# mLSTM scores two chunks ahead, states kept as the next chunk sees them, and the late adaLN rows in the GLA

## Chip, cores and metric

One Trainium2 chip, 8 cores. Four batches are each given to two cores; the second core of a pair works on the flipped sequence. The metric is the device time of one launch in microseconds, that of the slowest core.

## The reference

One block over 4096 latent tokens and 256 context tokens of width 1024, for a batch of 4. From a condition vector c, `mod = silu(c) @ w_ada + b_ada` gives six rows of 1024 (shift, scale and gate of the mixer, shift, scale and gate of the feed-forward layer). This product is what is called adaLN below; its chunks 0 and 1 modulate the first normalization, chunks 2 to 5 are first needed after both mixers. The tokens are normalized, modulated and projected, then go through two bidirectional linear-attention scans in chunks: a gated one (GLA) in row order, and an mLSTM in column order:

```python
w_intra = exp(log_intra - m_q[..., None]) * einsum('bhld,bhmd->bhlm', qc, kc)
w_inter = exp(log_inter - m_q)
num = einsum('bhlm,bhmv->bhlv', w_intra, vc) + w_inter[..., None] * einsum('bhld,bhdv->bhlv', qc, c)
den = sum(w_intra, axis=-1) + w_inter * einsum('bhld,bhd->bhl', qc, nv)
h = num / maximum(abs(den), exp(-m_q))[..., None]
c_new = decay * c + einsum('bhl,bhld,bhlv->bhdv', w_key, kc, vc)
n_new = decay * nv + einsum('bhl,bhld->bhd', w_key, kc)
```

The two directions are summed; each head's output is normalized and multiplied by a gate. Then follow a projection per branch, branch gates, the output projection, a gated residual, a SwiGLU layer with its own adaLN rows and a last normalization.

## The kernel before, in words

Each core owns 2048 latent tokens (16 tiles of 128) but scans all 34 tiles of its batch (2 of context, 32 latent). The program is a row of stages with a join of all engines between them: adaLN chunks 0 and 1; GLA pass 1 and pass 2; mLSTM pass 1 and pass 2; the tail (branch gates and projections, feed-forward layer). In each stage every engine has its own instruction stream, written out by hand in Python loops (`on_sp`, `on_pool`, `on_pe`, `on_act`, `on_dve`); the order of that code is the order of the work, and semaphores order it across engines. PSUM has eight banks; a stage takes them in turn from a ring (`R1`, `R2`), and a product waits until what its bank last held has been read.

GLA pass 1 goes through 34 tiles: two of context, then the latent tiles from the end. The first 18 (i < 18) update the state of one direction only; the core's own 16 (i >= 18) also keep what pass 2 needs. For each tile: SP loads x (L255), VectorE modulates it (L643, two tiles ahead), GpSimd adds the shift and so makes u (L322), SP transposes u by DMA (L262) and stores it (L263); TensorE makes the low-rank gate (L381), decays (L391), K and, for own tiles, Q (`projT`, L398), values (L405), transposed keys (`tpose`, L414) and the state product (`kv`, L425). `kv` of tile i-1 stands ahead of K's projection of tile i. VectorE scans the decays (L654), scales K and Q (L669, L675), updates the state (L692) and copies values (L713). For own tiles GpSimd writes the scaled state out (`states`, L360). GpSimd also starts one DMA per tile for i < 24 that casts a block of the branch weights (L326).

mLSTM pass 1 makes keys, queries and values for 17 chunks of 256 tokens and scans backward; a state is scaled by GpSimd with `mid` (L1006) and stored for each chunk. Pass 2 goes through the core's 16 chunks L in the forward direction. TensorE's order in a chunk is `outs(L)` (L1207 to L1213: query times state and weights times values for both directions, and the denominators), `kv2(L)` (L1226, L1232), `scores(L+1)` (L1175) with transposed keys (L1120), `adaln(L+1)` (L1244: a 1x256 part of adaLN chunks 2 to 5, 8 f32 products in two halves of w_ada) and `gate(L+1)` (L1187). VectorE: `ratio` (L1457 to L1461), `cupd2` (state update, L1470 to L1475), `hsum` (L1484), `masks(L+1)` (weights wT = scores times me, L1442 and L1445, and scaled keys, L1401), `adaln` (L1507, L1510), `youts` (L1492, L1498). ScalarE: scaled copies of the forward output (L1331), squares (L1340), a square root (L1342), then `gates2(L+1)` (sigmoids, L1323). GpSimd: `weights(L+1)` (me, L1027), the gate times a norm row (L1040), `state(L+1)` (Cfb, the scaled state in bf16, L1016 and L1017). SP loads tokens, states and w_ada blocks (`load_ada`, L911 to L920, the first ones late in pass 1), and stores adaLN rows (`store_ada`, L927) and y (L987).

## Time and profile before

| | us |
|---|---|
| median of 3 runs (lowest to highest) | 1947.5 (1944.24 to 1953.16) |
| the profiled execution | 1963.18 |
| its span on the slowest core, core 7 | 1962.1 |
| spans of the 8 cores | 1904.1 to 1962.1 |
| GLA pass 1, from its first product (96.8) to pass 2's (487.3) | 390.5 |
| GLA pass 2, to 630.5 | 143.2 |
| mLSTM pass 1, to 956.9 | 326.4 |
| mLSTM pass 2, to 1202.8 | 245.9 |
| tail, to the end of the span | 759.3 |

Busy shares of the span: TensorE 87%, its weight loads 54%, VectorE 47%, ScalarE 37%, GpSimd 28%. Times are microseconds from the start of the span. PE is TensorE, DVE VectorE, ACT ScalarE, POOL GpSimd, SP the queue engine that starts most DMAs. A row of the timeline gives the start, the length, engine, line, operation, result and operands with their shapes, how many instructions are drawn together (x4), and in brackets the idle time of that engine before it with what ended it. PEclk is the granted TensorE clock as a share of the full one.

### The profile page before, as it was taken

The page shows a single profiled execution, that of the slowest core. Times are in us where ns is not written, and L with a number is a line of the kernel's source. Part 1 is how long each engine was busy: PE and PEld are TensorE (multiplying, and loading weights), DVE is VectorE, ACT ScalarE, POOL GpSimd, SP SyncE. Part 2 cuts the span into 40 slices and gives each one's busy share as a digit, 9 for nine tenths or more (in the row PEclk, how much of TensorE's full clock was granted, in tenths as well). Part 3 has the DMA queues.
Part 4 walks back from the last instruction along what each step waited for, and adds up shares of the span by engine and source line. Part 5 has one row for each costly group of instructions (what it writes and reads, how often), then busy time and mean ns, then how long its engine had stood idle before and what let it go on. Part 6 is the DMA issues. An engine that isn't in the chain of part 4 may idle for free. (4 is left out here: it accounts for less than half of the span.)

```text
span 1962.1 us, 37101 instructions; the slowest of 8 cores (1904.1 to 1962.1 us)
## 1 busy us (share of the span) xinstructions
PE 1698.5 (87%) x12470; PEld 1063.1 (54%) x12470; DVE 918.1 (47%) x1773; ACT 724.5 (37%) x1577; POOL 541.7 (28%) x581
## 2 busy tenths in 40 slices
PE   8388888886786757699899986999998999999998
PEld 3166566665544534466455545887883444444443
DVE  1255567774554634467466762445444232221313
ACT  0155556662665423345355543222322121121211
POOL 4122235444776201143566651010101000000000
PEclk9679999998998978899999998999999999999999
DMA  9656666548696999998856665655469230110201
GB/s 248 108 122 137 148 145 189 172 152 198 178 209 146 94 119 117 114 173 155 191 145 175 170 167 159 160 157 143 137 173 288 76 108 1 54 55 1 87 1 64
DMA packets 272769, 266.53 MB, mean 136 GB/s; under 512 B 181059, under 2 KB 205671, under 8 KB 271848
## 3 DMA queue, kind: packets, MB, share of 16 engines
q1 hardware_dynamic: 257224, 223.55, 45.4%
q0 software_dynamic: 15360, 40.61, 15.7%
q8 instruction: 104, 1.70, 0.4%
q14 instruction: 81, 0.66, 0.1%
HBM read 198.42 MB, written 89.95 MB: 147 GB/s over the span
## 5 line engine op out<-in xcount | busy, mean ns | idle before, releaser
L1775 PE MATMUL ps<-sb_u2T,sb_big 128*128 128x512 bf16 x768 | 166.4, 379 | 0.0
L1892 DVE TENSOR_TENSOR sb_ws<-sb_ws,ps 128x512 bf16<-128x512 f32 x88 | 60.3, 688 | 214.9 <-PE ps L1775 213.1
L322 POOL TENSOR_TENSOR sb_u<-sb_xt,sb_big 128x1024 bf16<-128x1024 f32 x34 | 80.0, 2354 | 266.9 <-DVE sb_xt L643 266.9
L1820 ACT ACTIVATE sb_ws<-ps 128x512 f32<-128x512 f32 x88 | 52.2, 598 | 220.1 <-PE ps L1775 217.5
L1112 PE MATMUL ps<-sb_big,sb_uc 128*128 128x512 bf16 x544 | 126.6, 389 | 7.3 <-DVE sb_macc L1378 6.7
L1729 PE MATMUL ps<-sb_uT,sb_big 128*128 128x256 bf16 x1024 | 115.3, 276 | 16.9 <-PEq L78 15.8
L1775 PEld LDWEIGHTS ps<-sb_u2T,sb_big 128*128 128x128 bf16 x768 | 75.2, 98 | 90.6
L1006 POOL TENSOR_SCALAR sb_cbo<-sb_mC,sb_mmid 128x256 bf16<-128x256 f32 x64 | 57.9, 914 | 232.8 <-DMA cb_scr<-sb_cbo 142.6
L1094 PE MATMUL ps<-sb_uc,sb_big 128*128 128x258 bf16 x544 | 70.9, 291 | 56.5 <-DMA sb_uc<-u_scr 46.6
L1786 PE MATMUL ps<-sb_wb,sb_ws 128*128 128x512 bf16 x512 | 115.7, 379 | 4.4 <-DVE sb_ws L1892 4.4
L1729 PEld LDWEIGHTS ps<-sb_uT,sb_big 128*128 128x128 bf16 x1024 | 101.2, 99 | 31.1 <-issue 17.2
L1918 POOL TENSOR_TENSOR sb_ws<-sb_ws 128x1024 bf16<-128x1024 f32 x16 | 37.6, 2349 | 285.2 <-DVE sb_ws L1856 285.2
L1775 PE MATMUL ps<-sb_u2T,sb_wfa 128*128 128x512 bf16 x448 | 98.0, 379 | 7.0 <-DVE sb_ws L1845 4.1
L654 DVE TENSOR_TENSOR_SCAN sb_X<-sb_am,sb_spx 128x516 f32<-128x516 f32 x52 | 64.0, 1232 | 71.7 <-ACT sb_spx L553 70.8
L1112 PEld LDWEIGHTS ps<-sb_big,sb_uc 128*128 128x128 bf16 x544 | 52.9, 100 | 73.8 <-issue 19.9
L1094 PEld LDWEIGHTS ps<-sb_uc,sb_big 128*128 128x128 bf16 x544 | 55.6, 104 | 68.4 <-issue 57.1
L1376 DVE SCALAR_TENSOR_TENSOR sb_macc<-ps,sb_vpp,sb_macc 128x256 f32<-128x256 f32 (+1 forms) x132 | 54.9, 416 | 67.9 <-ACT sb_macc L1287 55.4
L1786 PEld LDWEIGHTS ps<-sb_wb,sb_ws 128*128 128x128 bf16 x512 | 49.8, 98 | 65.8 <-issue 6.3
L1775 PEld LDWEIGHTS ps<-sb_u2T,sb_wfa 128*128 128x128 bf16 x448 | 43.5, 98 | 60.8 <-issue 8.8
L1864 DVE TENSOR_TENSOR sb_ws<-ps,sb_ws 128x512 f32<-128x512 f32 x32 | 22.1, 692 | 113.6 <-PE ps L1729 113.6
L551 ACT ACTIVATE sb_spx<-ps 128x512 f32<-128x512 f32 x52 | 30.8, 592 | 117.2 <-PE ps L391 117.2
L1795 ACT ACTIVATE sb_ws<-sb_ws 128x1024 f32<-128x1024 f32 x16 | 16.9, 1059 | 154.0 <-DVE sb_ws L1848 148.2
(249 smaller groups left out, 3702.6 us busy)
## 6 DMA issues: line engine op xcount, KB each, us to landing
sb_xs<-x SPq DMA_DIRECT2D x32, 512.0 KB, 4.6
wfi_bf<-w_ffn_in POOLq DMA_DIRECT2D x16, 704.0 KB, 22.3
sb_awa<-w_ada SPq DMA_DIRECT2D x22, 512.0 KB, 5.1
sb_big<-w_in POOLq DMA_DIRECT2D x40, 256.0 KB, 11.8
u_scr<-sb_u SPq DMA_DIRECT2D x34, 256.0 KB, 4.9
sb_wa<-w_ada SPq DMA_DIRECT2D x16, 512.0 KB, 21.4
st_scr<-sb_stash SPq DMA_DIRECT2D x16, 512.0 KB, 3.9
sb_xt<-st_scr SPq DMA_DIRECT2D x16, 512.0 KB, 3.7
```

Of the source, the lines that this page charges most:

```text
L322: pool.tensor_tensor(out=u[i % 3][:], in0=xt[i % 2][:], in1=SH[c_], op=ALU.add).then_inc(s["u"], 1)
L654: dve.tensor_tensor_scan(out=flat(X[d]), data0=flat(am), data1=flat(spx[d]), initial=0.0, op0=ALU.mult, op1=ALU.add).then_inc(s["X"], 1)
L1006: pool.tensor_scalar(out=cbo[j % 2][:, h, :], in0=C[1][:, h, :], scalar1=mid[:, cc, 4 + h:5 + h], scalar2=None, op0=ALU.mult)
L1094: mm = pe.matmul(pb[:, 0:258], lhsT=wm[:, kc, K0 + h * 128:K0 + h * 128 + 128], rhs=u[:, kc, 15:273], start=(kc == 0), stop=(kc == 7))
L1112: mm = pe.matmul(pb[:, :], lhsT=u[:, kc, 16 + 128 * t:144 + 128 * t], rhs=wm[:, kc, V0 + half * 512:V0 + half * 512 + 512], start=(kc == 0 ...
L1376: dve.scalar_tensor_tensor(out=a_, in0=x0, scalar=cwf(w, 0), in1=a_, op0=ALU.mult, op1=ALU.add).then_inc(s["tap1"], 1)
L1729: mm = pe.matmul(pb[:, cc * 256:(cc + 1) * 256], lhsT=w_[:, kc, c + cc * 128:c + cc * 128 + 128], rhs=rhs[:, kc, :], start=(kc == 0), stop ...
L1775: mm = pe.matmul(pb[:, :], lhsT=w_[:, kc, c:c + 128], rhs=u2T[q % 2][:, kc, :], start=(kc == 0), stop=(kc == 7))
L1786: mm = pe.matmul(pb[:, :], lhsT=hT[:, f, t * 128:(t + 1) * 128], rhs=wfo_of(f)[:, half * 512:(half + 1) * 512], start=(f == 0), stop=(f == ...
L1820: act.activation(out=sa[n % 2], in_=ps[bk["fa"][n]][:, :], func=AF.Silu).then_inc(s["sa"], 1)
L1892: dve.tensor_tensor(out=hT[:, f, :], in0=sa[n % 2], in1=ps[bk["fb"][n]][:, :], op=ALU.mult).then_inc(s["hT"], 1)
L1918: pool.tensor_tensor(out=u2[i % 2], in0=xt, in1=SH2, op=ALU.add).then_inc(s["u2"], 1)
```

## The change

Four things are done together.

1. adaLN chunks 2 to 5 leave mLSTM pass 2. They are made in GLA pass 1: VectorE takes the even, GpSimd the odd blocks of 128 rows of w_ada (16 each, 128x1024 f32, 512 KB a load), multiplies each by its column of silu(c) and adds it up over four blocks; TensorE sums over the partitions with a row of ones (i = 7, 11, 15, 19); VectorE adds the bias rows. VectorE's part of tile i stands ahead of the modulate of tile i+2, GpSimd's right behind u of tile i, both for i = 2 to 17. The even blocks are loaded by SP, two of them ahead of the first x, the odd ones by GpSimd's own queue. The casts of branch weights move from i < 24 to i >= 10.
2. In GLA pass 1, TensorE's `kv(i-1)` stands behind K's projection of tile i in place of ahead of it.
3. The mLSTM states are kept as the next chunk sees them: the decay is put together from the totals of two neighbouring chunks (five small additions in place of one), the scaled keys take it in, `mid` and its two exponentials go, and GpSimd's four scalings of 128x256 become one copy of 128x1024, in pass 1 and in pass 2.
4. In mLSTM pass 2 scores and masks run two chunks ahead of the outputs (wT has two buffers). TensorE's order becomes outs(L), kv2(L), gate(L+1), scores(L+2); ScalarE's sigmoids come ahead of the squares; GpSimd's order becomes weights(L+2), state(L+1), gate(L+1).

The core of the diff:

```diff
+            def ada_src(m, odd):
+                kc, c = 2 * (m % 4) + odd, (2 + m // 4) * D
+                return wada_d[kc * 128:(kc + 1) * 128, c:c + D]
+            def load_ada_dve(m):
+                if m >= 2:
+                    sp.wait_ge(s_amD, m - 1)
+                sp.dma_start(out=awD[m % 2], in_=ada_src(m, 0)).then_inc(s_awD[m % 2], 16)
...
             def on_sp():
+                load_ada_dve(0)
+                load_ada_dve(1)
                 for i in range(NI + 6):
...
+                    if 4 <= i - 2 < 18:
+                        load_ada_dve(i - 4)
+                    ada_rows(i)
...
+            def load_ada_pool(m):
+                pool.dma_start(out=awP[m % 2], in_=ada_src(m, 1)).then_inc(s_awP[m % 2], 16)
+            def ada_pool(m):
+                a, kc = m // 4, 2 * (m % 4) + 1
+                pool.wait_ge(s_awP[m % 2], 16 * (m // 2 + 1))
+                if m % 4 == 0:
+                    if a >= 2:
+                        pool.wait_ge(s_ad, 2 * (a - 1))
+                    pool.tensor_scalar(out=accP[a % 2], in0=awP[m % 2], scalar1=sccs[:, kc, 0:1], scalar2=None, op0=ALU.mult).then_inc(s_amP, 1)
+                    pool.wait_ge(s_amP, m + 1)
+                else:
+                    pool.wait_ge(s_amP, m)
+                    pool.tensor_scalar(out=atmp, in0=awP[m % 2], scalar1=sccs[:, kc, 0:1], scalar2=None, op0=ALU.mult).then_inc(s_at, 1)
+                    pool.wait_ge(s_at, m - a)
+                    pool.tensor_tensor(out=accP[a % 2], in0=accP[a % 2], in1=atmp, op=ALU.add).then_inc(s_amP, 1)
+                if m + 2 < 16:
+                    load_ada_pool(m + 2)
             def on_pool():
+                load_ada_pool(0)
+                load_ada_pool(1)
...
                     pool.tensor_tensor(out=u[i % 3][:], in0=xt[i % 2][:], in1=SH[c_], op=ALU.add).then_inc(s["u"], 1)
-                    if i < 24:
-                        n, kc = i // 8, i % 8
+                    if 2 <= i < 18:
+                        ada_pool(i - 2)
+                    if i >= 10:
+                        n, kc = (i - 10) // 8, (i - 10) % 8
                         pool.dma_start(out=wbr_bf[n, kc * 128:(kc + 1) * 128, :], in_=(wbg_d, wbm_d, wo_d)[n][kc * 128:(kc + 1) * 128, :]).then_inc(s_wc, 16)
...
+                def ada_total(a):
+                    pe.wait_ge(s_amD, 4 * (a + 1))
+                    pe.wait_ge(s_amP, 4 * (a + 1))
+                    for half in range(2):
+                        pb = bank(R1, (s_ae, 2 * a + half + 1))
+                        hs_ = slice(half * 512, half * 512 + 512)
+                        pe.matmul(pb[0:1, :], lhsT=ones[:, 0:1], rhs=accD[a % 2][:, hs_], start=True, stop=False)
+                        pe.matmul(pb[0:1, :], lhsT=ones[:, 0:1], rhs=accP[a % 2][:, hs_], start=False, stop=True).then_inc(s_ad, 1)
...
+                    projT(i, 512, (s["kd"], zn(i + 1))).then_inc(s["k"], 1)
                     if i:
                         for n in upd_of(i - 1):
                             kv(n)
-                    projT(i, 512, (s["kd"], zn(i + 1))).then_inc(s["k"], 1)
...
+                    if i in (7, 11, 15, 19):
+                        ada_total((i - 7) // 4)
                     values(i)
...
+                def ada_dve(m):
+                    a, kc = m // 4, 2 * (m % 4)
+                    dve.wait_ge(s_awD[m % 2], 16 * (m // 2 + 1))
...
+                        dve.scalar_tensor_tensor(out=accD[a % 2], in0=awD[m % 2], scalar=sccs[:, kc, 0:1], in1=accD[a % 2], op0=ALU.mult, op1=ALU.add).then_inc(s_amD, 1)
...
+                    if 2 <= i < 18:
+                        ada_dve(i - 2)
                     if i + 2 < NI:
                         modulate(i + 2)
...
-                    for h in range(4):
-                        pool.tensor_scalar(out=Cfb[:, h, :], in0=C[0][:, h, :], scalar1=mid[:, cc, h:h + 1], scalar2=None, op0=ALU.mult)
+                    pool.tensor_copy(out=flat(Cfb), in_=flat(C[0]))
...
+                weights(1)
                 pool.wait_ge(s_mn, 16)
+                gate(0)
                 for L in range(16):
-                    if L + 1 < 16:
-                        weights(L + 1)
+                    if L + 2 < 16:
+                        weights(L + 2)
-                    pool.wait_ge(s["G"], 2 * L + 2)
-                    pool.tensor_tensor(out=Gg[L % 2], in0=Gg[L % 2], in1=mnorm[:], op=ALU.mult).then_inc(s["gg"], 1)
                     if L + 1 < 16:
                         state(L + 1)
+                        gate(L + 1)
...
                 scores(0)
-                adaln(0)
                 gate(0)
+                scores(1)
                 for L in range(16):
-                    pe.wait_ge(s_aev, L + 1)
                     outs(L)
                     if L < 15:
                         kv2(L)
-                        scores(L + 1)
-                        adaln(L + 1)
                         gate(L + 1)
+                    if L + 2 < 16:
+                        scores(L + 2)
...
                     e.then_inc(s["hf"], 1)
+                    if L + 1 < 16:
+                        gates2(L + 1)
                     act.wait_ge(s["hs"], L + 1)
...
                     hsum(L)
-                    if L < 15:
-                        masks(L + 1)
-                        adaln(L + 1)
+                    if L + 2 < 16:
+                        masks(L + 2)
                     youts(L)
```

## Rows read from the trace of the kernel before

**Rows 1.** Busy time by stage: window, length, each engine, PEclk, DMA, GB/s.

```profile
97.00:281.00 184.00, 160.48 (x1495) 114.43 (x1494) 104.16 (x149) 96.66 (x233) 50.94 (x36) 0.93 0.64 136
...
281.00:476.00 195.00, 171.67 (x1891) 132.40 (x1889) 132.86 (x190) 116.20 (x269) 100.19 (x94) 0.99 0.62 172
...
957.00:1203.00 246.00, 206.10 (x1770) 121.05 (x1769) 149.14 (x413) 121.28 (x272) 138.65 (x167) 0.95 0.60 153
```

**Rows 2.** Timeline of TensorE, mLSTM pass 2: start, duration, engine, line, operation, tiles.

```profile
973.13 0.27 PE L1207 MATMUL ps<-sb_Cfb,sb_mqT 128*128 128x256 bf16 x1
...
1069.33 0.27 PE L1207 MATMUL ps<-sb_Cfb,sb_mqT 128*128 128x256 bf16 x1
...
1074.08 0.38 PE L1175 MATMUL ps<-sb_mqT,sb_mkT 128*128 128x128 bf16 x4
...
1076.35 1.89 PE L1244 MATMUL ps<-sb_awa,sb_sccs 128*1 128x256 f32 x8
...
1079.90 3.63 PE L1187 MATMUL ps<-sb_big,sb_uo 128*128 128x512 bf16 x16
...
1183.59 0.27 PE L1207 MATMUL ps<-sb_Cfb,sb_mqT 128*128 128x256 bf16 x1
```

**Rows 3.** Timeline of VectorE (DVE), the same chunk of pass 2.

```profile
1073.29 0.17 DVE L1457 TENSOR_TENSOR sb_mrr<-ps,sb_iq 128x8 f32<-128x8 f32 x1 [2.82 <-PE ps L1213]
...
1076.15 1.66 DVE L1484 SCALAR_TENSOR_TENSOR sb_uc<-ps,sb_mrr,sb_uc 128x256 f32<-128x256 f32 x4 [0.15 <-issue]
...
1082.64 1.68 DVE L1498 SCALAR_TENSOR_TENSOR sb_myb<-sb_uc,sb_ssqM,sb_mGg 128x256 bf16<-128x256 f32 x4 [0.24 <-DVE sb_ssqM L1492]
```

**Rows 4.** Timeline of ScalarE (ACT), the same chunk of pass 2.

```profile
1074.19 1.57 ACT L1331 ACTIVATE sb_uc<-ps,sb_mrr 128x256 f32<-128x256 f32 x4 [3.59 <-DVE sb_mrr L1461]
...
1078.07 0.42 ACT L1340 ACTIVATE sb_mgl<-sb_uc 128x256 f32<-128x256 f32 x1 [2.30 <-DVE sb_uc L1484]
...
1082.07 1.28 ACT L1323 ACT_TABLE_LOAD   x1
...
1083.37 1.09 ACT L1323 ACTIVATE sb_uc<-ps 128x512 f32<-128x512 f32 x2
```

**Rows 5.** Timeline of GpSimd (POOL), the same chunk of pass 2.

```profile
1076.23 3.62 POOL L1016 TENSOR_SCALAR sb_Cfb<-sb_mC,sb_mmid 128x256 bf16<-128x256 f32 x4 [3.14 <-DVE sb_mn L1475]
...
1079.97 2.51 POOL L1027 TENSOR_TENSOR sb_me<-sb_cst,sb_ek 128x256 f32<-128x256 f32 x4
```

**Rows 6.** Waits of TensorE, 104 to 281: us in all, times, longest.

```profile
PE ps L381 <- DMA sb_uTr<-sb_u: 15.6, 12, 3.6
```

**Rows 7.** Timeline of GpSimd, GLA pass 1: u, tiles 3 and 18.

```profile
119.27 2.34 POOL L322 TENSOR_TENSOR sb_u<-sb_xt,sb_big 128x1024 bf16<-128x1024 f32 x1 [9.86 <-DVE sb_xt L643]
...
264.79 2.35 POOL L322 TENSOR_TENSOR sb_u<-sb_xt,sb_big 128x1024 bf16<-128x1024 f32 x1 [6.71 <-DVE sb_xt L643]
```

**Rows 8.** Timeline of VectorE, GLA pass 1: a modulate.

```profile
199.05 1.28 DVE L643 SCALAR_TENSOR_TENSOR sb_xt<-sb_xs,sb_gsmall,sb_big 128x1024 f32<-128x1024 f32 x1
```

**Rows 9.** Timelines of GpSimd and VectorE, the first two tiles of GLA pass 1.

```profile
88.66 2.34 POOL L322 TENSOR_TENSOR sb_u<-sb_xt,sb_big 128x1024 bf16<-128x1024 f32 x1 [54.70 <-DVE sb_xt L643]
...
88.99 3.09 DVE L643 SCALAR_TENSOR_TENSOR sb_xt<-sb_xs,sb_gsmall,sb_big 128x1024 f32<-128x1024 f32 x1 [0.49 <-ACT sb_gsmall L534]
```

**Rows 10.** Waits of TensorE, 281 to 476.

```profile
PE ps L425 <- ACT sb_kdT L598: 23.0, 16, 2.1
```

**Rows 11.** Groups by line and shape: busy, mean ns | idle before.

```profile
L654 DVE TENSOR_TENSOR_SCAN sb_X<-sb_am,sb_spx 128x516 f32<-128x516 f32 x52 | 64.0, 1232 | 71.7 <-ACT sb_spx L553 70.8
...
L360 POOL TENSOR_SCALAR sb_sbo<-sb_S,sb_decB 128x256 bf16<-128x256 f32 x64 | 57.9, 921 | 18.3 <-DVE sb_S L692 18.2
...
L145 PE MATMUL ps<-sb_wa,sb_srep 128*128 128x512 f32 x128 | 57.7, 614 | 7.5 <-DMA sb_wa<-w_ada 7.5
```

**Rows 12.** DMA issues: queue, count, KB each, median us to landing.

```profile
sb_awa<-w_ada SPq DMA_DIRECT2D x22, 512.0 KB, 5.1
...
wfi_bf<-w_ffn_in POOLq DMA_DIRECT2D x16, 704.0 KB, 22.3
```

More of the change, by code:

```diff
@@ L192, in gla_phase @@
             uTr = [alloc(st, "uTr%d" % i, [128, 8, 128], BF16) for i in range(3)]
-            uTo = [alloc(st, "uTo%d" % i, [128, 8, 128], BF16) for i in range(16)]
+            uTo_ = alloc(st, "uTo", [128, 16, D], BF16)
+            uTo = [uTo_[:, i, :].rearrange("p (a b) -> p a b", a=8) for i in range(16)]
             bg = alloc(st, "bg", [128, 16], F32)
@@ L240, in gla_phase @@
             own_n = lambda i: max(0, i - 18)
-            uT = lambda i: uTo[lt_of(i)] if own(i) else uTr[i % 3]
+            uT = lambda i: uTo[lt_of(i)] if own(i) else uTr[i % 3][:]
             upd = [(0, 1), (0, 0), (1, 1), (1, 0)] + [(i, 1) for i in range(2, NI - 1)]
@@ L695, in update, with ada_add @@
                     e.then_inc(s["S"], 1)
+                def ada_dve(m):
+                    a, kc = m // 4, 2 * (m % 4)
+                    dve.wait_ge(s_awD[m % 2], 16 * (m // 2 + 1))
+                    if m % 4 == 0:
+                        if a >= 2:
+                            dve.wait_ge(s_ad, 2 * (a - 1))
+                        dve.tensor_scalar(out=accD[a % 2], in0=awD[m % 2], scalar1=sccs[:, kc, 0:1], scalar2=None, op0=ALU.mult).then_inc(s_amD, 1)
+                    else:
+                        dve.wait_ge(s_amD, m)
+                        dve.scalar_tensor_tensor(out=accD[a % 2], in0=awD[m % 2], scalar=sccs[:, kc, 0:1], in1=accD[a % 2], op0=ALU.mult, op1=ALU.add).then_inc(s_amD, 1)
+                def ada_add(a):
+                    dve.wait_ge(s_ab, 16 * (2 * a + 2 + (2 if a >= 2 else 0)))
+                    if a:
+                        dve.wait_ge(s_ar, 32 * a)
+                    for half in range(2):
+                        n = 2 * a + half
+                        dve.wait_ge(s_ad, n + 1)
+                        dve.tensor_tensor(out=ar[half][0:1, :], in0=ps[bk["ad"][n]][0:1, :], in1=ab[half][0:1, :], op=ALU.add).then_inc(s_ae, 1)
+                        if a == 2:
+                            dve.wait_ge(s_ae, n + 1)
+                            dve.scalar_tensor_tensor(out=ar[half][0:1, :], in0=ar[half][0:1, :], scalar=1.0, in1=an[half][0:1, :], op0=ALU.add, op1=ALU.mult).then_inc(s_asc, 1)
                 modulate(0); modulate(1)
@@ L786, in gla_phase @@
                         take("z", R1)
+                if i in (7, 11, 15, 19):
+                    take("ad", R1); take("ad", R1)
                 take("v", R1); take("v", R1)
@@ L989, in on_sp @@
                     sp.wait_ge(s_yst[b], 64 * 8)
-                    sp.wait_ge(s_ar[b], 16 * 8)
             def on_pool():
@@ L1014, in state @@
                         pool.wait_ge(s["den"], L)
[L1015 to L1017 removed]
+                    pool.tensor_copy(out=flat(Cfb), in_=flat(C[0]))
+                    pool.tensor_copy(out=nfb[:], in_=nst[0][:]).then_inc(s["cf"], 1)
                 def weights(L):
@@ L1350, in on_dve @@
                 ones_tail(0, 15); ones_tail(0, 272); ones_tail(1, 272)
-                for d in range(2):
-                    for t in range(2):
-                        dve.memset(flat(wT[d][t]), 0.0).then_inc(s["z"], 1)
+                for b in range(2):
+                    for d in range(2):
+                        for t in range(2):
+                            dve.memset(flat(wT[b][d][t]), 0.0).then_inc(s["z"], 1)
                 dve.wait_ge(s["relS"], 1)
@@ L1538, in mlstm_phase @@
             R2 = (0, 6, 7)
+            order = [sbank, sbank, t2bank, obank, obank, sbank, sbank, t2bank]
             for L in range(16):
-                for lst, cnt in ((sbank, 2), (t2bank, 1 if L < 15 else 0), (obank, 2), (kbank, 2 if L < 15 else 0)):
-                    for _ in range(cnt):
-                        lst.append(R2[n % 3])
-                        n += 1
+                order += [kbank, kbank, obank, obank] if L < 15 else []
+                order += [sbank, sbank] if L + 2 < 16 else []
+                order += [t2bank] if L + 2 < 15 else []
+            for n, lst in enumerate(order):
+                lst.append(R2[n % 3])
             on_sp(); on_pool(); on_pe(); on_act(); on_dve()
```

153 lines of the change are left out of this document (59 added, 94 removed).

## The prediction, made before the changed kernel was run

> **What bounds the kernel now.** I read the busy time by stage first: the change touches three stages, and in each another thing is short [rows 1]. In mLSTM pass 2 (957 to 1203) TensorE is busy 206 us of 246. In the part of GLA pass 1 that both directions use (281 to 476) it is busy 171.7 of 195. In the part ahead of that (97 to 281) it is busy 160.5 of 184, with VectorE at 104 and GpSimd at 51.
>
> Then TensorE's timeline in pass 2. A chunk's outputs begin at 973.13 and, 15 chunks later, at 1183.59: a period of 14.03 us [rows 2]. Inside one: outputs and state update 4.75 (1069.33 to 1074.08), scores 2.27, the adaLN product 3.55 (1076.35 to 1079.90), the gate projection 3.63. These make up the 14.03 (the last projection overlaps the next outputs by 0.17), so TensorE's own row of work is the period; VectorE and ScalarE wait in it.
>
> GLA pass 1 ahead of 281 is a chain over two tiles. TensorE's wait for the transposed u (15.6 us in 12) is its largest there [rows 6]; GpSimd makes the u of tile 3 at 119.27 and that of tile 18 at 264.79, one each 9.70 us, and waits for VectorE's modulate before each [rows 7]. After 281, TensorE's idle 23.3 us is its wait for ScalarE's transposed keys ahead of the kv product: 23.0 us in 16, 1.44 each [rows 10].
>
> **Pass 2 of the mLSTM.** The product of 3.55 leaves, and the scores come a chunk earlier, so nothing of TensorE waits for masks. What is late next? I set VectorE's ratio at 0 (1073.29) and move the old rows to their new places [rows 3, 4]. The copies by ScalarE run from 0.90 to 2.47, hsum from 2.86 to 4.52, as now. TensorE ends the state update at 0.79 (1074.08) and now goes on with the gate: halves at 2.6 and 4.42. ScalarE's table load of 1.28 ends at 3.75, its second sigmoid (0.55) at about 5.07. Only then come the squares, which stood ahead of the sigmoids: from the first square to the end of sqrt is 3.99 (1078.07 to 1082.06), so 9.1. The outputs y start 0.58 behind sqrt and take 1.68 [rows 3], so 11.36, and the next ratio stands right behind them on VectorE. TensorE needs no longer: the gate to 4.42, scores 2.27, and outputs that are a part of the 4.75, at most 11.44. The chain ratio, sigmoid, sqrt, y becomes the bound.
>
> GpSimd's copy of the state has no row of its form. Its bounds are one 128x256 tensor_scalar, 0.92 [rows 11], and the four that it replaces, 3.62 [rows 5]. It may start at 2.94 (1076.23 less 1073.29), so it ends at 3.9 to 6.6, ahead of the outputs that read it (6.7): it does not bind directly. It does move what follows on GpSimd: the gate product (2.35 by the u row of the same size [rows 7]) and then four weights of 0.63 (2.51 in all [rows 5]). I take 2.35 for the copy (the row that moves as many elements from f32 to bf16), so weights run from 7.65 to 10.15, and y from 9.7: I add 0.3 for a y held up by them (why, below). Period 11.65, gain 2.38 x 15 = **-35.7**. Ends: 11.0 (copy short, sigmoids earlier) gives -45; 12.4 (two weights' 0.63 ahead of y) gives -24. Head and tail of the pass, and SP's queue, which loses its adaLN loads and stores, I cost at nothing: the period hides them.
>
> **GLA pass 1, start.** Two loads of 512 KB stand on SP ahead of the first x, two more on GpSimd's queue. Such a load lands in 5.1 [rows 12]. The first x comes later by 0 (the engines share) to 10 (both ahead of it); I take **+4**.
>
> **GLA pass 1, tiles 2 to 17.** VectorE gets 16 operations of 128x1024, the modulate's form, 1.28 each [rows 8], ahead of modulate(i+2). That modulate is on a chain of two tiles, so each costs at most 0.64 per tile if nothing else happens: +10 over 16. GpSimd gets a tensor_scalar and, three times of four, a tensor_tensor right behind u. The latter takes 2.35 like u. For the former I have 128x256 at 0.92 [rows 11]; the bounds are 0.92, if most of that is fixed, and 3.65 if it grows with elements. I take 3.65, since GpSimd's tensor_tensor grows so: 0.63 for 256 elements [rows 5], 2.35 for 1024 [rows 7].
>
> GpSimd had 7 us free in a tile, so this alone would fit. But the two engines hold each other up. At 88.66 GpSimd begins u for 2.34; at 88.99 VectorE begins a modulate and takes 3.09 in place of 1.28, ending 1.08 after GpSimd did [rows 9], as if it had run behind it. So I count what reads two SBUF inputs on VectorE and what runs on GpSimd as one row: u 2.34, tensor_scalar 3.65, tensor_tensor 2.35, and VectorE's scan 1.23 [rows 11], adaLN 1.28, modulate 1.28: 12.13. A tile without tensor_tensor has 9.78; the mean is 11.5, against 9.70 over the 15 steps from tile 3 to 18: 1.8 x 15 = **+27**. Ends: 0 (idle time covers it all) and +35 (12.1 in each). No row shows a tensor_scalar of GpSimd beside a VectorE operation with two inputs, so this is the least certain term.
>
> The Trainium skill ("SBUF — State Buffer", section Who interferes with whom) speaks against this change: a VectorE instruction with two SBUF inputs contends with any GpSimd instruction that reads SBUF, and in a two-port mode whoever issues first has the shared ports for its whole instruction. By that rule the tensor_scalars block too and the term is +27; by the one row read narrowly, for tensor_tensor alone, it would be near +10. Rows 9 agree with it for tensor_tensor.
>
> SP's added loads wait for adaLN operations that stand ahead, on VectorE, of the modulate whose u SP has just sent, so nothing queues behind them; the row stores wait for sums four tiles old. The casts of branch weights on GpSimd's queue move later and keep their 24 issues.
>
> **TensorE's sums.** 16 f32 products of 512 columns at 0.614 [rows 11] are 9.8; the first three groups of four lie where TensorE waits for u [rows 6], the last after 281: **+2.5**.
>
> **GLA pass 1, both directions.** K's projection ahead of kv covers the wait of 1.44, at most -23 [rows 10]. What is late next is the loop of GpSimd and VectorE: u 2.35, four state products 3.68 [rows 11], the two scans 2.46, modulate 1.28, and some 1.5 of cast, copies and hand-overs, 11.3 against 195/16 = 12.19. I take 0.85 x 16, **-13**; ends 0 and -23.
>
> **The rest.** mLSTM pass 1 gets shorter GpSimd work and small VectorE adds beside TensorE's matmuls; pass 2 of the GLA and the tail are the same: 0.
>
> **Sum.** +4 +27 +2.5 -13 -35.7 = -15.2. The profiled execution took 1963.2 (span 1962.1), 0.8% over the median of 1947.5; the terms are a few us each, so I carry them over unscaled: **1932**.
>
> **The rivals.**
> - The engines do not hold each other up, or the tensor_scalar is short. For: only u against modulate shows it, once. Against: that once is complete. Then GLA pays 10 in place of 27: 1915. Chance 0.27.
> - The copy of the state is long (3.62, as the four before it). Then gate product and weights of GpSimd run to 11.4 and meet y, from 9.7 on: three weights of 0.63 go in between, the period is 13.25, the gain 12 in place of 36: 1956, no change. For: it moves what they moved. Against: u, with more inputs, takes 2.35. Chance 0.18.
> - Slower: GpSimd starves on its own weight rows. Each is issued behind the operations of its tile and wanted two u's later, behind which u itself is queued. With operations of 8.4 and a landing L the tile takes (L + 8.4)/2, which decides from L = 14.6. A load of GpSimd's queue with 704 KB lands in 22.3 [rows 12], in a busier stretch; with that it is 15.35 a tile, +85 in place of +27: 1990. Against: SP's equal load lands in 5.1. Chance 0.10.
>
> **How the numbers follow.** The forecast keeps 0.45. Its own range is 1915 to 1950 (pass 2 from -45 to -24, tiles 2 to 17 down to +15 or up to +35). For 8 in 10 the range takes in the first two rivals with part of their bounds: 1902 to 1960. 0.5% is 9.7 us, about what a measurement of this kernel can tell from no change: under 1937.8 lie the first rival and seven tenths of the forecast, 0.59; over 1957.2 the last rival and some of the second, 0.17; between, 0.24.
>
> **What would show it.** Pass 2: outputs to outputs 11.65, VectorE waiting for sqrt, TensorE idle 2 a chunk. GLA: u each 11.5 from tile 3 to 18, with VectorE's scans and modulates at 2 to 4 us in place of 1.25 where GpSimd runs, or GpSimd's own stretched; then 11.3 a tile without the wait for keys. A u interval near 10 makes the first rival right; a GpSimd wait for its weight rows the last; y of over 3 us in pass 2 the second. If the period stays at 14, my reading of TensorE as the bound was wrong.

## The result, and the profile after

The changed kernel is faster: a median of 1896.8 us in 4 runs (1884.8 to 1906.8), beside 1945.9 for the kernel before, a ratio of 0.975 (95% interval 0.970 to 0.980). The forecast was 1932, with 1902 to 1960 as its range: the sign is right, the gain three times as large. The profiled execution took 1905.9 (span 1904.8, core 7). Later runs were on other chips, where the kernel before had medians of 1955 to 1958, so they are compared by ratio. Times and ratios of this document leave out executions in which the cores of a die show a lower granted clock than the others and the time is some per cent longer.

To see where the gain came from I take each stage from its first product to the next one's first product, on every core, and the mean over the eight cores of one profiled execution. "Step" is from u to u in GLA pass 1, tiles 3 to 18 and 18 to 33; "period" is from outputs to outputs in mLSTM pass 2:

```
us, mean of 8 cores     first     step    step   GLA 2   GLA 2   mLSTM   mLSTM   period  tail    span
                        product   3-18    18-33  begins          pass 1  pass 2
before                   96.0      9.64   11.83  485.3   144.1   292.1   243.6   13.88   760.4   1925.4
changed                 102.4     10.62   11.00  496.6   144.0   273.5   207.4   11.44   762.7   1884.2
long_copy               103.7     10.56   11.08  498.3   143.4   278.3   206.5   11.37   763.2   1889.6
states_only              98.5      9.73   11.87  491.5   143.6   286.5   242.6   14.01   763.5   1927.6
ada_moved               105.0     10.52   11.07  498.6   143.8   280.0   252.5   14.47   764.0   1938.8
kv_first                104.5     10.73   12.11  517.9   144.1   284.1   207.6   11.42   764.3   1917.9
no_pool_half            100.3     10.40   11.03  490.6   143.8   271.7   205.7   11.29   761.2   1873.1
no_dve_half              95.4      9.56   10.93  470.6   146.3   270.4   204.5   11.24   760.5   1852.3
late_loads               99.2     10.57   11.06  492.4   143.9   268.6   208.6   11.49   762.0   1875.5
casts_late              103.2     10.59   11.04  496.5   144.3   257.7   258.7   14.83   762.2   1919.4
changed_again           104.0     10.58   11.12  500.2   144.5   275.6   206.2   11.36   762.7   1889.1
ada_behind              104.5     10.22   11.05  493.5   144.0   274.5   208.4   11.50   763.8   1884.2
casts_spread            103.5     10.64   11.02  498.5   145.0   279.6   215.2   11.95   765.5   1903.8
combined                100.6     10.22   11.10  490.8   144.9   257.6   205.9   11.32   763.9   1863.1
```

By stage the change is +11.3 (GLA pass 1, with what lies ahead of it), 0, -18.6, -36.2 and +2.3: -41.2 in the mean core. The slowest core gained 57 (1962.1 to 1904.8), because in the kernel before it was the one with the longest mLSTM pass 1 (326 us; the others 274 to 304; now 286 and 265 to 285).

Busy time by stage of core 7 after, in the columns of [rows 1]:

```profile
97.00:286.00 189.00, 166.84 (x1410) 110.34 (x1411) 127.32 (x158) 87.94 (x214) 128.83 (x68) 0.88 0.71 189
286.00:502.00 216.00, 186.01 (x2008) 140.44 (x2007) 144.37 (x208) 125.18 (x287) 122.49 (x108) 0.95 0.76 188
...
648.00:934.00 286.00, 253.42 (x2014) 170.87 (x2014) 181.13 (x432) 129.26 (x309) 41.40 (x80) 0.94 0.97 146
934.00:1140.00 206.00, 150.38 (x1514) 101.64 (x1515) 143.12 (x393) 116.95 (x270) 96.59 (x119) 0.94 0.45 108
```

GpSimd's busy time ahead of tile 18 goes from 51 [rows 1] to 129 us in 189, and in mLSTM pass 2 TensorE is busy 150 of 206, no longer 206 of 246.

**mLSTM pass 2.** One chunk on TensorE, then VectorE, ScalarE and GpSimd; the same chunk in all four, to be laid beside [rows 2 to 5]:

```profile
1044.99 3.61 PE L1253 MATMUL ps<-sb_big,sb_uo 128*128 128x512 bf16 x16
1048.44 0.39 PE L1241 MATMUL ps<-sb_mqT,sb_mkT 128*128 128x128 bf16 x4
1049.05 0.38 PE L1241 MATMUL ps<-sb_mqT,sb_mkT 128*128 128x128 bf16 x4 [0.22 <-ACT sb_mGg L1372]
...
1050.30 0.27 PE L1273 MATMUL ps<-sb_Cfb,sb_mqT 128*128 128x256 bf16 x1 [0.15 <-issue]
```

```profile
1044.18 0.15 DVE L1511 TENSOR_TENSOR sb_mrr<-ps,sb_iq 128x8 f32<-128x8 f32 x1
...
1047.38 1.66 DVE L1538 SCALAR_TENSOR_TENSOR sb_uc<-ps,sb_mrr,sb_uc 128x256 f32<-128x256 f32 x4 [0.15 <-issue]
...
1053.87 1.78 DVE L1552 SCALAR_TENSOR_TENSOR sb_myb<-sb_uc,sb_ssqM 128x256 bf16<-128x256 f32 x4 [0.24 <-DVE sb_ssqM L1546]
1055.57 0.15 DVE L1511 TENSOR_TENSOR sb_mrr<-ps,sb_iq 128x8 f32<-128x8 f32 x1
```

```profile
1047.02 1.28 ACT L1372 ACT_TABLE_LOAD   x1 [0.38 <-PE ps L1253]
1048.31 1.08 ACT L1372 ACTIVATE sb_mGg<-ps 128x512 f32<-128x512 f32 x2
1049.30 0.42 ACT L1391 ACTIVATE sb_junkM<-sb_uc 128x256 f32<-128x256 f32 x1
...
1052.99 0.30 ACT L1393 ACTIVATE sb_ssqM<-sb_ssqM,sb_cvals 128x4 f32<-128x4 f32 x1
```

```profile
1047.42 1.04 POOL L1077 CAST sb_Cfb<-sb_mC 128x1024 bf16<-128x1024 f32 x1 [4.63 <-DVE sb_mn L1529]
...
1049.54 2.36 POOL L1096 TENSOR_TENSOR sb_mGg<-sb_mGg,sb_mnorm 128x1024 f32<-128x1024 f32 x1 [0.95 <-ACT sb_mGg L1372]
1051.86 2.32 POOL L1088 TENSOR_TENSOR sb_me<-sb_cst,sb_ek 128x256 f32<-128x256 f32 x4
```

With the ratio at 0 (1044.18), the second sigmoid ends at 5.2, sqrt at 9.1, y begins at 9.69 and the next ratio at 11.39: the forecast chain had 5.07, 9.1, 9.7 and 11.36. VectorE goes from y to the next ratio without idle time, so it is the bound here; TensorE waits for the ratio, 23.9 us in 14 chunks or 1.7 in each, where 2 of idle time were forecast. The copy of the state takes 1.04 (I had taken 2.35 between bounds of 0.92 and 3.62); GpSimd's weights run to 1054.2 and y takes 1.78 in place of 1.68, so y is held up by 0.1, not 0.3.

**GLA pass 1.** GpSimd's timeline, then VectorE's; u of tiles 3 and 18 stand first and last, beside [rows 7]:

```profile
119.89 2.35 POOL L392 TENSOR_TENSOR sb_u<-sb_xt,sb_big 128x1024 bf16<-128x1024 f32 x1 [6.34 <-DVE sb_xt L727]
...
181.18 2.84 POOL L377 TENSOR_SCALAR sb_uTo<-sb_uTo,sb_sccs 128x1024 f32<-128x1024 f32 x1
184.16 2.36 POOL L379 TENSOR_TENSOR sb_uTo<-sb_uTo 128x1024 f32<-128x1024 f32 x1
...
191.43 3.74 POOL L377 TENSOR_SCALAR sb_uTo<-sb_uTo,sb_sccs 128x1024 f32<-128x1024 f32 x1
...
285.88 2.36 POOL L392 TENSOR_TENSOR sb_u<-sb_xt,sb_big 128x1024 bf16<-128x1024 f32 x1 [8.06 <-DVE sb_xt L727]
```

```profile
184.57 3.03 DVE L790 SCALAR_TENSOR_TENSOR sb_uT<-sb_uc,sb_sccs,sb_uT 128x1024 f32<-128x1024 f32 x1
...
190.90 1.63 DVE L738 TENSOR_TENSOR_SCAN sb_X<-sb_am,sb_spx 128x516 f32<-128x516 f32 x1
```

The two engines do hold each other up, both ways: VectorE's adaLN operation, begun 0.41 behind GpSimd's addition, takes 3.03 in place of 1.28, and GpSimd's tensor_scalar, begun inside VectorE's scan, takes 3.74 in place of 2.84. The rule of the Trainium skill that the prediction drew on ("SBUF — State Buffer", section Who interferes with whom) names any GpSimd instruction that reads SBUF, and the row at 191.43, 3.74 in place of 2.84, agrees for tensor_scalar too. Yet core 7's step is 11.07 and the mean 10.62: the holds are there, the price is not the one that I had set.

TensorE's wait for the transposed keys, 23.0 us in [rows 10], and its wait for u, 15.6 in [rows 6], became, in the two stretches of this kernel:

```profile
PE ps L497 <- ACT sb_kdT L682: 0.8, 1, 0.8
```

```profile
PE ps L453 <- DMA sb_uTr<-sb_u: 16.0, 9, 4.1
```

**mLSTM pass 1**, which I had set at nothing. Busy time of the stage before (core 7), then TensorE's longest wait in it, before and after:

```profile
628.00:957.00 329.00, 256.78 (x2017) 171.56 (x2018) 179.15 (x424) 130.41 (x311) 85.16 (x128) 0.89 1.04 132
```

```profile
PE ps L1094 <- DMA sb_uc<-u_scr: 46.6, 3, 25.7
```

```profile
PE ps L1160 <- DMA sb_uc<-u_scr: 22.4, 3, 13.1
```

TensorE does the same work (256.8 and 253.4 us) in a stage 43 us shorter; it waits half as long for DMA transposes of u, 22.4 in place of 46.6, in a stage whose DMA share was 1.04 and is 0.97. The other idle time that went is in smaller waits.

### The profile page after: what moved, and what is told of

Same layout as the page of the kernel before. It is cut to its first block and busy times, and to the rows that moved or that the text cites. A ratio compares the mean times of both kernels' runs of the same rounds, so it can differ in the third digit from the quotient of the medians.

```text
span 1904.8 us, 36507 instructions; the slowest of 8 cores (1864.3 to 1904.8 us)
## 1 busy us (share of the span) xinstructions
PE 1665.0 (87%) x12246; PEld 1048.0 (55%) x12246; DVE 947.6 (50%) x1787; ACT 718.9 (38%) x1573; POOL 554.7 (29%) x529
## 5 line engine op out<-in xcount | busy, mean ns | idle before, releaser
L1937 DVE TENSOR_TENSOR sb_ws<-sb_ws,ps 128x512 bf16<-128x512 f32 x88 | 60.3, 688 | 215.2 <-PE ps L1820 213.4
L1178 PE MATMUL ps<-sb_big,sb_uc 128*128 128x512 bf16 x544 | 122.4, 379 | 4.9 <-DVE sb_macc L1432 4.3
L1160 PE MATMUL ps<-sb_uc,sb_big 128*128 128x258 bf16 x544 | 71.2, 292 | 32.2 <-DMA sb_uc<-u_scr 22.4
L1178 PEld LDWEIGHTS ps<-sb_big,sb_uc 128*128 128x128 bf16 x544 | 51.7, 98 | 68.3 <-issue 11.8
L1069 POOL CAST sb_cbo<-sb_mC 128x1024 bf16<-128x1024 f32 x16 | 16.6, 1037 | 238.6 <-DMA cb_scr<-sb_cbo 129.7
L738 DVE TENSOR_TENSOR_SCAN sb_X<-sb_am,sb_spx 128x516 f32<-128x516 f32 x52 | 68.2, 1315 | 26.2 <-ACT sb_spx L637 25.0
L776 DVE SCALAR_TENSOR_TENSOR sb_S<-sb_S,sb_decB,ps 128x256 f32<-128x256 f32 x128 | 52.9, 475 | 55.5 <-PE ps L497 55.5
L432 POOL TENSOR_SCALAR sb_sbo<-sb_S,sb_decB 128x256 bf16<-128x256 f32 x64 | 69.1, 1089 | 15.8 <-DVE sb_S L776 15.7
```

The lines of the kernel that those rows point to most:

```text
L432: e = pool.tensor_scalar(out=sbo[g % 2][:, h, :], in0=S[1][:, h, :], scalar1=decB[g % 2][:, h:h + 1], scalar2=None, op0=ALU.mult)
L738: dve.tensor_tensor_scan(out=flat(X[d]), data0=flat(am), data1=flat(spx[d]), initial=0.0, op0=ALU.mult, op1=ALU.add).then_inc(s["X"], 1)
L776: e = dve.scalar_tensor_tensor(out=S[1][:, h, :], in0=S[1][:, h, :], scalar=decB[i % 2][:, h:h + 1], in1=kvp, op0=ALU.mult, op1=ALU.add)
L1160: mm = pe.matmul(pb[:, 0:258], lhsT=wm[:, kc, K0 + h * 128:K0 + h * 128 + 128], rhs=u[:, kc, 15:273], start=(kc == 0), stop=(kc == 7))
L1178: mm = pe.matmul(pb[:, :], lhsT=u[:, kc, 16 + 128 * t:144 + 128 * t], rhs=wm[:, kc, V0 + half * 512:V0 + half * 512 + 512], start=(kc == 0 ...
L1937: dve.tensor_tensor(out=hT[:, f, :], in0=sa[n % 2], in1=ps[bk["fb"][n]][:, :], op=ALU.mult).then_inc(s["hT"], 1)
```

## The experiments

Each is an edit of the changed kernel where nothing else is said. The stage means stand in the table above.

**long_copy: is it GpSimd's shorter copy that shortens pass 1 of the mLSTM?**

```diff
-                    pool.tensor_copy(out=flat(cbo[j % 2]), in_=flat(C[1]))
+                    for h in range(4):
+                        pool.tensor_scalar(out=cbo[j % 2][:, h, :], in0=C[1][:, h, :], scalar1=one_c, scalar2=None, op0=ALU.mult)
```

> The changed kernel with one thing put back: in mLSTM pass 1 GpSimd writes the state with four scalings of 128x256 (by 1.0) in place of one copy of 128x1024. Pass 1 of the mLSTM took 292 us before (mean of the cores, first keys to first scores of pass 2) and 273.5 in the changed kernel. Theory 1, the shorter copy is what shortened it (the next casts and transposes are issued behind it): pass 1 returns to 285 to 295 and the time is some 15 us above that of the changed kernel, near 1912. Theory 2, the copy is hidden and the gain comes from elsewhere (casts that start earlier, cores that stand otherwise to each other): pass 1 stays within 5 us of 273, the time near 1897.

Pass 1 took 278.3, between the two forecasts; ratio 0.978 (0.971 to 0.984), which does not separate it from the changed kernel. To read more than the mean, I split the stage by its 17 chunks, from first key product to first key product. The runs casts_late and combined below have no wait for transposes in this stage: a chunk takes 14.4 to 14.8 us in them (the first two 18 and 21, the last 16). What another kernel takes above casts_late lies at the third chunk and at chunks 4 to 11:

```
us above casts_late, mean of 8 cores  third chunk   chunks 4 to 11   cores begin the     closest two pairs of
                                                                     stage within        casts, by core
before (long copies)                      7.9           26.5              8               6.4 to 12.9
long_copy                                 0             21.2             14               6.5 to 8.9
ada_moved (long)                          0             23.0             21               6.1 to 9.8
states_only (short)                      13.5           15.1              7              14.9 to 17.2
kv_first (short)                          7.0           19.8             11              14.7 to 17.2
changed (short)                           3.8           12.0             18              15.3 to 17.2
changed_again (short)                     3.3           14.7             13              15.2 to 17.1
ada_behind (short)                        3.0           13.7             23              13.7 to 17.2
no_pool_half (short)                      3.6           10.7             19              14.2 to 17.2
no_dve_half (short)                       2.6           10.6             21              13.7 to 16.9
late_loads (short)                        0             10.8             15              14.6 to 17.2
casts_spread, casts_late, combined        0              0               11 to 16         (no pairs)
```

Most of this time is TensorE's wait for transposes (21.5 of 34.4 us before, 9.9 of 15.9 in the changed kernel, in the mean core); the rest is smaller waits and, at a lower granted clock (0.89 and 0.94 on core 7 in the rows above), slower products.

In chunks 4 to 11 the copy decides: 21 to 27 us with long copies, 11 to 15 with short ones, with kv_first at 20 between. What it changes is when GpSimd issues its casts of the feed-forward weights (DMAs from DRAM to DRAM that turn f32 into bf16, two of 704 KB behind each copy). With long copies every one of the 24 cores has a pair that follows another within 6 to 13 us; with short ones none of the 64 cores has one within 13.7 (last column). Core 2 of long_copy, then of the changed kernel:

```profile
708.00 1.10 POOL L1118 DMA_DIRECT2D wfi_bf<-w_ffn_in  x2
713.19 3.63 POOL L1070 TENSOR_SCALAR sb_cbo<-sb_mC,sb_cvals 128x256 bf16<-128x256 f32 x4 [4.09 <-DVE sb_mn L1453]
...
716.92 1.10 POOL L1118 DMA_DIRECT2D wfi_bf<-w_ffn_in  x2
751.83 3.63 POOL L1070 TENSOR_SCALAR sb_cbo<-sb_mC,sb_cvals 128x256 bf16<-128x256 f32 x4 [33.81 <-DMA cb_scr<-sb_cbo]
```

```profile
695.29 1.03 POOL L1117 DMA_DIRECT2D wfi_bf<-w_ffn_in  x2
712.98 1.04 POOL L1069 CAST sb_cbo<-sb_mC 128x1024 bf16<-128x1024 f32 x1 [16.66 <-DMA cb_scr<-sb_cbo]
...
714.09 1.02 POOL L1117 DMA_DIRECT2D wfi_bf<-w_ffn_in  x2
731.74 1.04 POOL L1069 CAST sb_cbo<-sb_mC 128x1024 bf16<-128x1024 f32 x1 [16.63 <-DMA cb_scr<-sb_cbo]
```

Two pairs 8.9 us apart are followed by 34 us in which the store of the state does not land; pairs 18.8 apart keep that wait at 17.

**states_only: the kernel before with the third part alone.** The edit is the part of the diff on `mid`, `dec`, `cbo` and `Cfb`.

> The kernel before with the third part of the change alone: states kept as the next chunk sees them, so one copy for four scalings in both passes, no wait for mid ahead of the first cast, three more small additions. Theory 1 (shorter copy) and the theory that the casts' earlier start does it: mLSTM pass 1 falls from 292 to about 273, the time to about 1927. Theory 3, the gain comes from the GLA, which lets the cores arrive otherwise: pass 1 stays near 292 and the time within 5 us of the kernel before. Pass 2 of the mLSTM keeps its period of 14.0 in each case, as TensorE's row of work is unchanged.

Ratio 0.995 (0.992 to 0.999). Pass 1 is 286.5, 5.6 less than before, where the first theories had 273: the time lost in chunks 4 to 11 falls from 26.5 to 15.1, but seven cores wait at the third chunk (13.5 in the mean). The period of pass 2 stays at 14.0, as expected. So the third part alone is worth about half a per cent.

**ada_moved: the first two parts alone** (the changed GLA; the mLSTM of before without its adaLN).

> The first two parts alone: the whole GLA of the changed kernel, and the mLSTM of the kernel before without its adaLN loads, products and stores; scores one chunk ahead, sigmoids behind the square root, four scalings of the state. Theory A, the two-chunk lead of the scores and the sigmoids moved ahead are needed for the gain of pass 2: the period stays at 12.5 to 13 us, pass 2 near 225, where the changed kernel has 11.4 and 207. Theory B, taking the product of 3.55 out of TensorE's row is all of it: the period is 14.03 less 3.55, 10.5, up to 11.4 where ratio, sqrt and y bound it, pass 2 at 195 to 208. GLA as in the changed kernel. mLSTM pass 1: 292 by the theory of the shorter copy, 273 if the GLA does it.

Ratio 1.004 (1.001 to 1.008): 3.55 us of products a chunk are gone from pass 2, and its period went from 13.88 to 14.47. On core 3, TensorE's timeline and its stage:

```profile
1053.92 5.18 PE L1290 MATMUL ps<-sb_big,sb_uo 128*128 128x512 bf16 x16 [2.53 <-DVE sb_mwT L1545]
```

```profile
980.00:1140.00 160.00, 123.75 (x1054) 75.02 (x1053) 95.98 (x267) 82.89 (x183) 89.46 (x107) 0.84 0.35 94
```

Where the products stood, TensorE now waits 2.53 for VectorE's masks, and the projection behind that wait takes 5.18 in place of 3.63 [rows 2]: the granted clock of the stretch is 0.84, so part of it is at the lower of its two levels (1.2 GHz and 2.4). In the kernel before the same stage has 0.95 [rows 1]. The 3.55 went to 2.5 of waiting (27.8 in 11 chunks) and 1.5 of a slower projection. The Trainium skill ("TensorE: Matmul & The Clock Gate", section The HAM clock gate) says that throttled is the default state and activity releases it; the row agrees, with idle time ahead of a slow projection. Theory A held in its direction; the period lies above its 12.5 to 13. What the changed kernel has beyond this run is the third part and the fourth, and the third alone left the period at 14.0 (states_only), so the gain comes with the fourth. Its pieces (the lead of two chunks, the projection right behind the state update, the sigmoids ahead of the squares) were not run one by one, nor the fourth part without the first: that the lead counts most, because it takes away the wait for masks in this row, is argued and not shown. Pass 1 is 280.0, between its two forecasts.

**kv_first: kv ahead of K's projection again.**

```diff
-                    projT(i, 512, (s["kd"], zn(i + 1))).then_inc(s["k"], 1)
                     if i:
                         for n in upd_of(i - 1):
                             kv(n)
+                    projT(i, 512, (s["kd"], zn(i + 1))).then_inc(s["k"], 1)
```

> The changed kernel with kv of tile i-1 put back ahead of K's projection of tile i in GLA pass 1. My account: the step per own tile returns from 11.0 to 11.8 us and the time rises by some 12 us, to 1909; the tiles ahead of them stay at 10.6. Rival, GpSimd's and VectorE's loop or the moved casts gave that gain: own tiles stay at 11.0 and the time does not move.

The own tiles returned to 12.11 a step (11.00; the forecast was 11.8), GLA pass 2 begins 21 us later, and the ratio is 0.987 (0.984 to 0.991). The wait is back, 22.3 us in 16 on core 5:

```profile
PE ps L497 <- ACT sb_kdT L682: 22.3, 16, 3.2
```

**no_pool_half and no_dve_half: what do the tiles pay for?** Each leaves out one engine's loads and operations, so that the adaLN rows lack half of the blocks; one execution of each is read, for its steps.

> The changed kernel without GpSimd's half of the adaLN blocks: its 16 loads, 16 tensor_scalars and 12 additions are left out, and TensorE sums VectorE's half alone, so the adaLN rows 2 to 5 lack the odd blocks. The u step from tile 3 to 18 is 9.64 us before and 10.62 in the changed kernel (mean of the cores). Theory 1, the two engines hold each other up on top of the chain: the step falls to 9.6 to 10.0. Theory 2, what costs is VectorE's operation ahead of the modulate, on a chain of two tiles: the step stays at 10.28 (9.64 and 0.64) or above.

> The changed kernel without VectorE's half: its 16 loads and 16 operations are left out, and TensorE sums GpSimd's half alone, so the adaLN rows 2 to 5 lack the even blocks. Theory 1, the engines hold each other up (GpSimd's operations of 2.35 to 2.84 stand against scans and modulates): the step stays near 10.2 or above, with scans and modulates of over 2 us among VectorE's. Theory 2, GpSimd's work hides and VectorE's operation on the chain is the cost: the step falls to 9.6 to 9.8.

Without GpSimd's half the step is 10.40, without VectorE's 9.56 (before: 9.64, both: 10.62). So theory 2 held: VectorE's operation costs 0.76 a tile, more than my 0.64; GpSimd's 5.2 us a tile cost 0.22 on top, and alone nothing. (The six profiles with this part of the changed kernel unaltered have 10.52 to 10.64, so 0.22 is clear of what differs between profiles.) Each half also takes its loads with it: without SP's, the first u came at 89.9, with them alone at 94.8.

**late_loads: the first adaLN loads behind the first x.**

```diff
-                load_ada_dve(0)
-                load_ada_dve(1)
                 for i in range(NI + 6):
+                    if i == 2:
+                        load_ada_dve(0)
+                        load_ada_dve(1)
```

with GpSimd's first two loads behind its u of tiles 0 and 1 likewise.

> The changed kernel with the first two adaLN loads of SP behind the first two x tiles and those of GpSimd behind its u of tiles 0 and 1, in place of ahead of them. The first u came at 87.7 us before and at 96.9 in the changed kernel (mean of the cores), the first low-rank product at 96.0 and 102.4. If the loads ahead of x are what delays it, both come back to within 1.5 us of before, and the time falls by 4 to 6 us; if the delay has another cause, they stay. Rival on the other side: adaLN's first blocks come too late for tiles 2 and 3, and the u of tile 3 is not earlier than at 124.2.

The first u came at 90.8 (96.9 in the changed kernel, 87.7 before) and the first product at 99.2: two thirds and half of the delay are gone, not all as forecast; what delays the rest stays open. GLA pass 2 begins 4.2 earlier; ratio 0.967 (0.958 to 0.976), which does not separate it from the changed kernel.

**casts_late: the casts of the feed-forward weights out of pass 1.**

> The changed kernel with the 16 casts of the feed-forward weights (704 KB each, GpSimd's queue) moved from chunks 1 to 8 of mLSTM pass 1 to chunks 0 to 11 of pass 2. Theory 1, pass 1 of the mLSTM is long where its transposes of u meet these casts, and how badly they meet is what differs between the kernels and the cores (265 to 326 us): pass 1 falls to 250 to 258 on every core, with TensorE's chunks 14.5 us each from the second on, and the cores' spread of it is under 6 us. Theory 2, the transposes are slow by themselves: pass 1 stays at 265 to 286. Pass 2 pays if its own loads now wait: its period stays at 11.4 if they hide, else up to 12.5. By theory 1 with a hidden pass 2 the time is some 20 us under that of the changed kernel.

Pass 1 is 257 to 258 on all eight cores, chunks 3 to 16 at 14.4 to 14.8: theory 1 held, the whole spread of that stage is these casts meeting transposes (the 22 of 256 KB, which stayed in its later half, cost nothing alone). But pass 2 pays 51 us. Its period is 14.83, and TensorE waits there for the transposed tokens of its gate (core 7; the stretch from 920 to 1150 also has a granted clock of 0.83):

```profile
PE ps L1258 <- DMA sb_uo<-u_scr: 27.8, 2, 19.0
```

The profiled span was 1938.0; its two times, 1939.0 and 1946.7, are too few for a ratio.

**changed_again: a second profile of the changed kernel.**

> The changed kernel itself once more, so that the two kernels of this call have its time on the same chip, and for a second look at mLSTM pass 1. If the length of that stage is a matter of how casts and transposes happen to meet, its mean over the cores differs from the 273.5 of the first profile by several us, with other cores the longest; if it is set by the kernel, it is 272 to 275 with cores 1 and 7 the longest again. The other stages within 1.5 us of the first profile.

Pass 1 was 275.6, with cores 1 and 5 the longest (289 and 291) in place of 1 and 7: the mean moved by 2.1, and which core suffers changes. So a difference of that size between two profiles of this stage says nothing. Its two times, 1905.7 and 1912.8, are too few for a ratio.

**ada_behind: VectorE's adaLN operation behind the modulate.**

```diff
-                    if 2 <= i < 18:
-                        ada_dve(i - 2)
                     if i + 2 < NI:
                         modulate(i + 2)
+                    if 2 <= i < 18:
+                        ada_dve(i - 2)
```

> The changed kernel with VectorE's adaLN operation of tile i behind the modulate of tile i+2 in place of ahead of it. Theory 2 (what costs is the operation's place on the chain of two tiles): the u step from tile 3 to 18 falls from 10.62 to 9.6 to 9.9, the stage and the time are 10 to 15 us shorter. Theory 1 (the engines hold each other up): the operation now stands beside GpSimd's u and waits for it, so the state update behind it comes later and the step stays at 10.4 to 10.9.

The step fell to 10.22, below theory 1's span and above theory 2's. So 0.40 of the 0.98 was the operation's place ahead of the modulate. Part of the rest is that the modulate itself is now held up at times (1.28 is its length alone; core 7, VectorE):

```profile
185.57 3.34 DVE L727 SCALAR_TENSOR_TENSOR sb_xt<-sb_xs,sb_gsmall,sb_big 128x1024 f32<-128x1024 f32 x1
```

Ratio 0.975 (0.967 to 0.982): the 6 us (15 steps of 0.40) are in the profile, not in what the timing can tell.

**casts_spread: one cast a chunk.**

> The changed kernel with the 16 casts of 704 KB spread over all 16 chunks of mLSTM pass 1, one each, in place of two in each of the first 8; the casts of the second weight stay in chunks 9 to 16. If two casts at once are what delays the transposes, pass 1 falls from about 270 towards the 257.7 that it takes without these casts, to 258 to 264 on every core, and the time by 8 to 12 us. If the amount counts and not the rate, the waits move to the later chunks and pass 1 stays at 268 to 275.

The first eight chunks with casts, now one of 704 KB each, wait for nothing. The last eight have such a cast and two or three of 256 KB, on average 1408 KB, as much as two of 704. The waits come there, from the 12th of the 17 chunks on and most in the last five (21.6 us above casts_late), and spill into pass 2: 279.6 and 215.2, ratio 0.980 (0.975 to 0.984). Neither forecast held in its numbers: half the rate costs nothing, the whole rate costs no less than before, at another place.

**combined:** late_loads, ada_behind, one cast a chunk, and the 22 casts of 256 KB moved to the tail. The last part of the edit:

```diff
+                    for n in range(2 * i, min(2 * i + 2, 22)):
+                        r = slice(n * 128, (n + 1) * 128)
+                        pool.dma_start(out=wfo_bf[r, :], in_=wfo_d[r, :]).then_inc(s_foc, 16)
```

> The changed kernel with three edits together: the first adaLN loads behind the first x tiles; VectorE's adaLN operation behind the modulate; one cast of 704 KB in each of the 16 chunks of mLSTM pass 1, and the casts of the second feed-forward weight (22 of 256 KB) moved from there to the tail, two behind each of GpSimd's first 11 additions. Theory: pass 1 of the mLSTM is at 257 to 260 on all cores (one such cast in a chunk cost nothing in chunks 1 to 8 of the kernel that spread them, and nothing else is left in the later ones), GLA pass 2 begins 8 to 11 us earlier than in the changed kernel, the tail stays at 762 to 765: 20 to 25 us under the changed kernel, a ratio to the kernel before of about 0.963. Rival: the casts cost wherever they stand, the tail gets longer by what pass 1 gains, as pass 2 did when it had them, and the time is that of the changed kernel within 8 us.

A median of 1874.4 beside 1957.1 for the kernel before: ratio 0.957 (0.953 to 0.961), where the changed kernel has 0.975 (0.970 to 0.980). Pass 1 is 256 to 259 on every core, the tail 763.9, so the rival is out; GLA pass 2 begins 5.8 earlier than in the changed kernel, less than the forecast 8 to 11. In pass 1 of core 3 TensorE's waits, with none for transposes among them, are:

```profile
PE ps L1194 <- DVE sb_mn L1438: 3.5, 1, 3.5
PE ps L1173 <- DVE sb_macc L1427: 1.4, 4, 0.4
```

## Why the prediction was wrong, step by step

- **"The rest", mLSTM pass 1 at 0: this step failed.** It is -18.6 in the mean core and -41 on the core that set the time before. The prediction put GpSimd's shorter work "beside TensorE's matmuls" at nothing without asking what TensorE waits for there. That is not GpSimd's copy but transposes of u (46.6 us on core 7, in the kernel before), and these are late when pairs of casts follow each other closely. The shorter copy changes when the casts are issued. Shown: without the casts of 704 KB the stage is 257.7 everywhere; short copies keep the pairs 13.7 us or more apart, and the copy's length moves the time lost in chunks 4 to 11 by 6.5 to 9.2 (long_copy against the two profiles of the changed kernel) or 11.4 (states_only against before). Not shown: the rest of the 18.6, and why the third chunk waits on several cores in the kernels whose cores enter the stage within 12 us (on four to seven), on one or two in some others and in long_copy, ada_moved and late_loads on none. That the cores then get in each other's way fits the table, but no run set that spread alone. Nor does a run tell what casts and transposes share, the core's own DMA engines or the memory behind them.
- **Tiles 2 to 17, +27: the size failed.** It was +14.7 over 15 steps. The holds between VectorE and GpSimd are real, tensor_scalar among them, but a row of all operations is not what sets the step: both engines are busy for two thirds of the stretch (127 and 129 of 189), and the idle time takes most of them. VectorE's operations give 0.76 of the 0.98; putting them behind the modulate takes 0.40 off. The tensor_scalar took 2.84, not 3.65. The first rival (1915, with +10) had the nearer price and the chain as its cause; its condition, engines that do not hold each other up, did not hold.
- **Start, +4:** +6.4 at the first product; the loads ahead of x are half of it at the first product and two thirds at the first u (late_loads). The term was a little small.
- **Both directions, -13:** -12.4, by the mechanism named (kv_first).
- **TensorE's sums, +2.5:** too small to be told from the rest of the stage.
- **Pass 2, -35.7:** -36.2, and the period 11.44 for 11.65, by the chain of ratio, sigmoid, sqrt and y. The reading of the kernel before, that TensorE's own row of work is the period, was incomplete: with the product of 3.55 gone and the rest of that pass as before (ada_moved) the period did not fall.
- **The second rival** (a long copy of the state) was decided by 1.04 against 3.62; **the third** (GpSimd starving) did not come up: GpSimd's idle time in the stage is put down to VectorE's modulate.

With mLSTM pass 1 at its measured -18.6 the sum would have been 1913, and with the tiles also as measured 1901, beside 1896.8. With every stage as measured in the mean core (-41.2) it is 1906; the time is the slowest core's, which gained more, so that the 1901 lies so near is in part luck.

## What to carry to other kernels

Where a stage's length differs from core to core, look for two kinds of transfers that meet, and ask of each edit when it will issue its DMAs, not only how long its engine is busy. Taking work out of the engine that looks full was worth nothing here, as the work had filled a wait; look first for what that wait is and take it out too. Where two engines hold each other up, as here, look at their idle time before you add up their common row: GpSimd's 5.2 us a tile cost 0.22, VectorE's 1.28 on the chain from one tile to the next cost 0.76.

## What was not expected of the hardware

- GpSimd's copy of 128x1024 from f32 to bf16 takes 1.04 us, its four scalings of 128x256 take 3.62 [rows 5], one scaling of 128x1024 in f32 takes 2.84, and an addition of that size 2.36.
- A GpSimd tensor_scalar that begins inside a scan of VectorE takes 3.74 in place of 2.84.
- With 16 casts of 704 KB on GpSimd's queue of each core, two at a time, the stage with the DMA transposes was 16 to 34 us longer than without them (273.5 and 292.1 against 257.7); one a chunk of 14.5 us, with no other cast beside it, they cost nothing (257.6).
